# Smaller pieces and a new common order of turns in a two-set decoder layer

## The diff under test

The estimates (`time_table`, the `t_...` functions and the values behind `yield`) are dropped; the strings give the whole order. Pieces are smaller. On TensorE gate and up are two pieces, a down product and an output product are two halves each, the mixer's front is four pieces and its back two, and scores and head outputs are pieces of their own. On ScalarE the two tanh of the recurrence and the two copies of the short convolution are separate, and VectorE's copies and layer-norm steps are split likewise. All four strings are new. The banks are still taken in rotation from six, and a ring buffer is still released at its last use. Of the strings only the last lines are shown here.

```diff
 TURNS = {
     "tensor": turns(
...
-        "b2abababa5ba4ba3bababa3b2ab3a3b6abababab2ab2ab2aba2b3aba2baba2bababa3b5ab3a2b3ababababababababababababababababababababababababab4"),
+        "a13b2a4ba14b4ab12ab13ama2b3m8abamama9m2a3b5ab7a7b3a4bab6a4bab3a2b3a6b4a7babab6a10b3ab4ab3ab3a5b4a2baba3b4aba4b4a2bab3ab2a2ba3b3a4b3a2ba2ba"
...
+        "2b2ab6a25b23a12b3aba3bab5ab3a7b3aba9b2a8b3ab3a5b9aba5b10aba2ba3b2a5ba2bab16ab2a8b4a5ba2b2ab10a4b3a4b5a11b3a2ba2bab2ab3a5b5a4bab3a8b8a6b3a2"
...
+        "b10a6baba2b5a2ba3b3a2b3a2b6a6b7a6b2ab2ab2abab2ab"),
...
     "vector": turns(
...
-        "abababababababababababababababab4a8b8"),
+        "2b2dc3df3dc4d3cda2d3ad2a5da4fa6d3a3dab3ab20a16b8a4b8a4b8a16b5ab3a2b4ab4a2b5a5ba2b5aba3b4a3babab4aba3b6a4b"),
...
 def in_turn(engine, **streams):
 
-    due = {k: next(g, None) for k, g in streams.items()}
-    for k in TURNS.get(engine, ""):
-        assert due[k] is not None, (engine, k)
-        due[k] = next(streams[k], None)
-    while any(d is not None for d in due.values()):
-        k = min((d, k) for k, d in due.items() if d is not None)[1]
-        due[k] = next(streams[k], None)
+    for g in streams.values():
+        next(g, None)
+    for k in TURNS[engine]:
+        next(streams[k], None)
+    for k, g in streams.items():
+        assert next(g, "end") == "end", (engine, k)
...
                     h_group(si, tag, g, b[:, :n], sv[:, 0], n, j == 0).then_inc(*pe_ffn.up("gate", si, tag, sid, j))
+                    yield
                     b = bank(("up", si, tag, sid, j), dve_ffn, "mul", si, tag, sid, j)
...
-                    group(b[:, :n], pairs).then_inc(*pe_norm.up("y", si, tag, sid, d))
-                    freed((sid, si, tag, "dn", d), [(si, tag, "wd", i) for i in wd_slabs(d)], pe_norm)
+                    for half in range(2):
+                        if half:
+                            yield
+                        for k in range(11 * half, 11 * half + 11):
+                            ins = pe.matmul(b[:, :n], *pairs[k], start=(k == 0), stop=(k == NFC - 1))
+                    ins.then_inc(*pe_norm.up("y", si, tag, sid, d))
+                    slabs.done(pe, [(si, tag, "wd", i) for i in wd_slabs(d)], pe_norm, "y", si, tag, sid, d)
...
-                svA = slab(si, "mx", "za", c)[:, :].rearrange("p (s k f) -> p s k f", s=2, k=8)
                 if c:
                     pe.wait_ge(*act_mix("tanh", si, sid, c - 1))
                 h_group(si, "mx", g, ps[g.stat][:, :n], svB[:, 1], n, c == 0).then_inc(*pe_mix.up("z6", si, sid, c))
+                yield
                 b = bank(("z5", si, sid, c), dve_mix, "glu", si, sid, c)
                 h_group(si, "mx", g, b[:, :n], svB[:, 0], n, False).then_inc(*pe_mix.up("z5", si, sid, c))
+                slabs.done(pe, [(si, "mx", "zb", c)], pe_mix, "z5", si, sid, c)
+                yield
+                svA = slab(si, "mx", "za", c)[:, :].rearrange("p (s k f) -> p s k f", s=2, k=8)
...
                 act.activation(out=g.r32[:, :n], in_=ps[bank_of["lr", si, sid, c]][:, :n], func=AF.Tanh, bias=hb[:, 0, c:c + 1], scale=0.5).then_inc(
                     *act_mix.up("tr", si, sid, c))
+                yield
+                tables(GELU, SILU)
                 act.wait_ge(*pe_mix("li", si, sid, c))
...
                         dve.tensor_tensor(out=cg, in0=cg, in1=for_groups(mean, jn), op=ALU.subtract).then_inc(*dve_mix.up("t0", si, sid, d))
+                        yield
                         if d == 0:
                             dve.wait_ge(*act_norm("lnrstd", si, "ln", sid))
```

More of the change, by code:

```diff
@@ L114, with __init__, begin, wait @@
     tensor_tensor_scan = preload_act_table_set = memset = reciprocal = dma_start = wait_ge = then_inc = op
+class Slabs:
+    def __init__(self, arrived):
+        self.arrived, self.order, self.number, self.free = arrived, [], {}, {}
+    def begin(self):
+        self.order, self.number = [], {}
+    def wait(self, engine, n):
+        engine.wait_ge(self.arrived[n % NRING].sem, 16 * (n // NRING + 1))
+    def use(self, pe, key):
+        if key not in self.number:
+            n = self.number[key] = len(self.order)
+            self.order.append(key)
+            self.wait(pe, n)
+        return self.number[key] % NRING
+    def done(self, pe, keys, sig, *event):
+        for key in keys:
+            self.free[self.number[key]] = (sig, event)
+class Banks:
+    def __init__(self):
+        self.of = {}
+        self.begin()
+    def begin(self):
+        self.turn, self.gone = {}, {}
+    def take(self, pe, name, pool, sig, *event):
+        n = self.turn.get(pool, 0)
+        self.turn[pool] = n + 1
+        b = pool[n % len(pool)]
+        if b in self.gone:
+            pe.wait_ge(*self.gone[b][0](*self.gone[b][1]))
+        self.gone[b] = (sig, event)
+        self.of[name] = b
+        return b
+class Tables:
+    def __init__(self):
+        self.now = None
+    def need(self, act, *fits):
+        if self.now not in fits:
+            self.now = fits[0]
+            act.preload_act_table_set(fits[0])
 class Half:
@@ L128, in n_out @@
     return PROMPT[sid][si] + NS * (sid == "b" and (si == S_IN and tag in ("f0", "mx") or si == S_OUT and tag in ("at", "f1")))
[L131 to L140, removed]
 def wd_slabs(d):
     return list(range(22 * d // 16, (22 * d + 21) // 16 + 1))
[L147 to L205, removed]
@@ L208, in memory_units @@
[L208 to L223, removed]
@@ L226, in last_use @@
[L226 to L249, removed]
-            key, us, slabs, gap, after = units[s][pos[s]]
-            if any(k not in at for k, _ in after):
-                continue
-            when = max([before[s] + gap] + [at[k][1] + g for k, g in after])
-            n = len(number)
-            ok = True
-            for sl in slabs:
-                if sl in number:
-                    when = max(when, avail[number[sl]])
-                else:
-                    if n - NRING >= 0 and n - NRING not in free:
-                        ok = False
-                        break
-                    when = max(when, free.get(n - NRING, 0.0) + 5.0, (avail[-1] if avail else 8.0) + 3.3 * (n - len(number) + 1))
-                    n += 1
-            if ok:
-                ready[s] = when
-        assert ready, (pos, t)
-        now = [s for s in ready if ready[s] <= t]
-        if not now:
-            t = min(ready.values())
-            continue
-        if "m" in now or "s" in now:
-            s = "m" if "m" in now else "s"
-        elif len(now) == 2:
-            s = "a" if ahead["a"] - ahead["b"] < LAG else "b"
-        else:
-            s = now[0]
-        key, us, slabs, gap, after = units[s][pos[s]]
-        for sl in slabs:
-            if sl not in number:
-                n = number[sl] = len(number)
-                avail.append(max(free.get(n - NRING, 0.0) + 5.0, (avail[-1] if avail else 8.0) + 3.3))
-        at[key] = (t, t + us)
-        t += us
-        before[s] = t
-        for sl in slabs:
-            if last[sl] == key:
-                free[number[sl]] = t
-        if s in ahead:
-            ahead[s] += nominal[pos[s]]
-        pos[s] += 1
-    return at, last
@@ L350, in build_program @@
     o_cc_s_new = dout("o_cc_s_new", [128, 8 * NREQ * 8])
-    at, last = time_table()
-    def start(*key):
-        return at[key][0]
-    def end(*key):
-        return at[key][1]
-    known = {}
-    def t_tail(sid, si, c):
-        key = ("tail", sid, si, c)
-        if key not in known:
-            t = at[sid, si, "mx", "bk", c][1]
-            known[key] = max(t, t_exp(sid, si, c - 1) + 5.5) if c else t
-        return known[key]
-    def t_exp(sid, si, c):
-        t = t_tail(sid, si, c) + 1.2
-        if sid == "a":
-            mine = at[sid, si, "mx", "bk", c][1]
-            near = [k for k in range(8) if 0.0 < at["b", si, "mx", "bk", k][1] - mine < PAIR]
-            if near:
-                return max(t, t_tail("b", si, near[0]) + 1.15)
-        return t
-    def t_gelu(sid, si, c):
-        t = at[sid, si, "mx", "fr", c][1]
-        return max(t, t_exp(sid, si, c - 2) + 5.5) if c >= 2 else t
-    def t_xc(sid, si, c):
-        t = at[sid, si, "mx", "bk", c][0] + 0.6
-        return max(t, t_tail(sid, si, c - 1) + 2.1) if c else t
     with ExitStack() as st:
@@ L520, in tensor_program @@
         def tensor_program(pe):
-            del slab_order[:]
-            number = {}
-            turn = {"n": 0}
-            gone = [None] * NROT
+            slabs.begin()
+            banks.begin()
             def slab(*key):
-                if key not in number:
-                    n = number[key] = len(slab_order)
-                    slab_order.append(key)
-                    pe.wait_ge(slab_in[n % NRING].sem, 16 * (n // NRING + 1))
-                return ring[number[key] % NRING]
-            def freed(unit, keys, sig):
-                for key in keys:
-                    if last[key] == unit:
-                        slab_free[number[key]] = (sig.sem, sig.count)
```

(99 more changed lines are left out.)

162 lines of the change are left out of this document (83 added, 79 removed).

## The computation

```python
def decoder_layer(x, conv4_buf, lru_h0, conv31_buf, mem_k, mem_v, p):
    x = x + FFN_RES * rmsnorm(swiglu(rmsnorm(x, p['g_ff1_pre']), p['ff1_w_gate'], p['ff1_w_up'], p['ff1_w_down']), p['g_ff1_post'])
    mix, new_conv4, new_h, new_conv31 = token_mixer(rmsnorm(x, p['g_mix_pre']), conv4_buf, lru_h0, conv31_buf, p)
    x = x + rmsnorm(mix, p['g_mix_post'])
    x = x + rmsnorm(memory_attention(rmsnorm(x, p['g_mem_pre']), mem_k, mem_v, p['w_q'], p['w_o']), p['g_mem_post'])
    x = x + FFN_RES * rmsnorm(swiglu(rmsnorm(x, p['g_ff2_pre']), p['ff2_w_gate'], p['ff2_w_up'], p['ff2_w_down']), p['g_ff2_post'])
    return x, new_conv4, new_h, new_conv31
```

## Baseline

| what | value |
|---|---|
| median of 3 runs | 2114.24 us |
| profiled execution: its own time, its span | 2119.7 us, 2118.2 us |
| spans of the eight cores | 2091.9 to 2118.2 us |
| TensorE busy | 1876.0 us, 89% |
| ScalarE busy | 1053.3 us, 50% |
| VectorE busy | 884.9 us, 42% |
| mean granted clock of TensorE, slowest core | 0.939 |
| ScalarE table loads | 167, 214.3 us |

### Profiler output for the unedited kernel

How to read it: one execution, slowest core, us unless ns; L and a number is a source line. 1 busy time by engine, 2 the same in 40 slices (tenths; PEclk the granted TensorE clock), 3 DMA queues, 4 the chain that set the end, 5 groups by cost and what they waited for, 6 DMA issues and landing times.

```text
span 2118.2 us, 41690 instructions; the slowest of 8 cores (2091.9 to 2118.2 us)
## 1 busy us (share of the span) xinstructions
PE 1876.0 (89%) x14742; PEld 1211.8 (57%) x14744; DVE 884.9 (42%) x1989; ACT 1053.3 (50%) x2001; POOL 220.9 (10%) x421
## 2 busy tenths in 40 slices
PE   6999898769989989988859899999999885999996
PEld 3555565555657756757646556655655554655663
DVE  2220466774342052056674342043126677445213
ACT  2322468985642232256786631242145898665122
POOL 1101111100111120001110000000110110000100
PEclk9999999979989989999969999999998997999998
DMA  9698556634499999648764544566663674424641
GB/s 183 108 185 134 85 94 124 119 61 80 103 171 171 162 168 182 111 80 133 128 110 81 127 83 75 91 125 129 115 106 49 109 125 90 80 41 80 101 70 68
DMA packets 78072, 234.91 MB, mean 111 GB/s; under 512 B 8080, under 2 KB 25360, under 8 KB 77456
## 3 DMA queue, kind: packets, MB, share of 16 engines
q0 software_dynamic: 60048, 208.53, 58.1%
q1 hardware_dynamic: 17824, 23.71, 3.9%
HBM read 428.78 MB, written 13.38 MB: 209 GB/s over the span
## 4 chain that ended last, share of the span: by engine, by line
PE 67%; DVE 13%; ACT 8%; issue 6%; DMA 4%; DVEq 0%; POOL 0%; ACTq 0%; SPq 0%; POOLq 0%
PE ps L553 55%; PE ps L722 5%; ACT L855 2%; PE ps L659 2%; DMA ring<-wgu 2%; PE ps L575 2%; DVE x_b L1137 2%; DVE yg_b L1135 1%; DVE yg_a L1118 1%; PE ps L568 1%; DMA ring<-taps 1%; PE ps L647 1%; PE ps L636 1%; DVE x_a L1137 1%; DVE yg_a L1135 1%
## 5 line engine op out<-in xcount | busy, mean ns | idle before, releaser
L553 PE MATMUL ps<-yg_a,ring 128*128 128x384 bf16 x2976 | 523.4, 334 | 18.4 <-ACT TX_b L926 10.0
L553 PE MATMUL ps<-yg_b,ring 128*128 128x384 bf16 (+1 forms) x2976 | 456.5, 310 | 8.9 <-ACT TX_a L926 8.7
L553 PEld LDWEIGHTS ps<-yg_a,ring 128*128 128x128 bf16 x2976 | 295.5, 100 | 222.9 <-issue 44.4
L553 PEld LDWEIGHTS ps<-yg_b,ring 128*128 128x128 bf16 x2976 | 290.9, 98 | 153.7 <-issue 13.2
L553 PE MATMUL ps<-big_a,ring 128*128 128x384 bf16 x1248 | 215.8, 327 | 4.0 <-DVE big_a L1334 2.1
L855 ACT ACT_TABLE_LOAD x167 | 214.3, 1283 | 4.0 <-PEq L310 1.1
L553 PE MATMUL ps<-big_b,ring 128*128 128x384 bf16 (+2 forms) x1504 | 201.7, 285 | 6.4 <-DMA ring<-kTs 3.2
L1147 DVE TENSOR_TENSOR big_b<-Cp_b,ps 128x384 bf16<-128x384 f32 (+1 forms) x132 | 67.3, 510 | 311.1 <-PE ps L553 302.7
L907 ACT ACTIVATE Cp_a<-ps 128x384 f32<-128x384 f32 x132 | 64.8, 491 | 247.1 <-PE ps L553 233.5
L1147 DVE TENSOR_TENSOR big_a<-Cp_a,ps 128x384 bf16<-128x384 f32 x132 | 72.6, 554 | 244.1 <-PE ps L553 243.3
L553 PEld LDWEIGHTS ps<-big_a,ring 128*128 128x128 bf16 x1248 | 121.6, 98 | 83.9 <-issue 7.1
(11 more groups left out here) (265 smaller groups left out, 2424.2 us busy)
## 6 DMA issues: line engine op xcount, KB each, us to landing
ring<-wgu POOLq DMA_DIRECT2D x132, 512.0 KB, 9.9
ring<-wd POOLq DMA_DIRECT2D x66, 512.0 KB, 6.8
ring<-win POOLq DMA_DIRECT2D x48, 512.0 KB, 9.1
ring<-taps POOLq DMA_DIRECT2D x48, 512.0 KB, 8.8
ring<-wout POOLq DMA_DIRECT2D x24, 512.0 KB, 9.9
ring<-kTs POOLq DMA_DIRECT2D x16, 512.0 KB, 8.1
ring<-vs POOLq DMA_DIRECT2D x16, 512.0 KB, 10.4
ring<-taps POOLq DMA_DIRECT2D x24, 256.0 KB, 8.2
```

What stands on the lines that cost most here:

```text
L553: ins = pe.matmul(out, l, m, start=(k == 0), stop=(k == n - 1))
```

## Timing with the edit

Run time went down by 4.0%.

The changed kernel takes 2032.92 us (median of 10 runs) against 2117.08 us before, a ratio of 0.960 (95% interval 0.959 to 0.961): 84 us less. Some runs of either kernel fell in a state in which a die's clock is lower; ratios and profiles here leave them out.

The account below looks back on a forecast made before the run. TensorE was taken to bound the kernel, its matmuls unchanged, so only idle time and clock could move. Terms -23, -18, -8, -6 and +8 us summed to -47 us, giving 2068 us, range 2000 to 2135.

Parts of the forecast that it names:

- Where: Whole kernel: idle time, 242 us of the span, can be won in the mixer, nothing in the feed-forward stages.
- Layer-norm stretches: Three mixer layer-norm stretches: a third of about 70 us of TensorE idle time goes, -23 us.
- Chunk stretches: Six chunk stretches of the mixer: a third of some 55 us of TensorE idle time goes, -18 us.
- Waits for the squares: TensorE's waits for the squares, 20.8 us and the like for set a, lose about -8 us.
- Less time at a low clock: TensorE: less time after idling at a low clock gives about -6 us.
- The tail: Kernel's end: both sets close together, eight VectorE pairs (9.2 us) no longer overlapped with TensorE, up to +8 us.
- The way to a slower kernel: Fixed orders: engines wait behind late inputs, 40 us lost over some 130 set changes, 2145 us; slower's chance 0.21.

## Afterwards

### Why the direction was right and the size too small

The main cause of the 84 us is that TensorE's turns in the mixer are parted, together with orders of the engines made for it. A front's four products and a back's two convolutions no longer run in one block, so results that ScalarE or VectorE stand for come earlier, and TensorE in turn waits less for them. With 38 of the 45 parted fronts and backs joined again and nothing else changed, the kernel took 2084.8 us, 52 us more than the changed one, and set a's three mixers were 53 us longer. With all other pieces of three engines joined instead, it took 2038.4 us, 5 us more. How one block costs time was seen in one chunk of the kernel with joined fronts and backs: ScalarE stood 3.7 us for set b's short convolution behind a's whole front, VectorE 3.1 us for ScalarE, and TensorE 1.9 us for VectorE. In the changed kernel none of the three waits was there. That the other chunks lose their time in the same way was not looked at.

Parted pieces without the new orders bring little: the new code with the old order of turns took 11 us less than the kernel before, and its earlier return of slabs is all that is new in it. Nor does the 52 us tell what the best order of whole pieces would reach: where whole pieces stood was taken from their first or last part, and no order was made anew for them.

The forecast was 2068 us, 46 us below the 2114.24 us that it started from and 49 us below 2117.08 us; it came to 2032.9 us, 84 us less, within the range of 2000 to 2135. Step by step:

- **Where: right in the main.** The forecast placed idle time to be won in the mixer and none in the feed-forward stretches. 79 of the profile's 87 us came in the three mixers of set a, 53 us of them idle time. The stages of set a between them gave 21 us too, 6 of them idle time, and the last stage with its tail took 12 us more. The full feed-forward stretches stayed at 328 products in 53 us and clock 1.00.
- **Layer-norm stretches, -23 us: wrong.** A third of their idle time was to go by filling waits. From the last convolution of a to b's last layer-norm result, the three passes took 69, 77 and 75 us before and 68, 74 and 76 us after, and their idle time went from 75.9 to 67.4 us, 8.5 us less. TensorE's waits for set a's SiLU pieces went from 44.0 to 37.7 us only. ScalarE was busy for 63 and 67 us of the stretches of passes 1 and 2 before, and for 65 and 66 us after. The likely reading is that ScalarE bounds them and the other set too has no products ready; no run tests it.
- **Chunk stretches, -18 us: mis-sized.** These go from set a's last normed input to its last convolution result, ahead of the layer norm. They shrank by 51 us (16, 16 and 19). The 55 us of idle time that the forecast took there were 57.9 us, but not a third of it went but 40 us: 24.2, 15.1 and 18.6 us became 11.9, 2.8 and 2.8 us. There ScalarE was busy for 126 of 169, 86 of 127 and 114 of 147 us, against 63 of 77 and 67 of 75 us in the layer-norm stretches. So it was less of a bound and late at single points; the forecast took the same third for both kinds of stretch.
- **Waits for the squares, -8 us: right.** TensorE's waits for the squares of both sets, 40.0 us, are 28.9 us after. What these 11 us gave in time no run shows by itself.
- **Less time at a low clock, -6 us: mis-sized.** The same products took 1876.0 us of busy time before and 1834.7 us after, 41 us less. In the kernel before, the 36 products of a long convolution took 3.04 us at a granted clock of 0.50 after a wait of 2.0 us, and 1.71 us at 1.00 in the changed kernel where no wait stood before them. In the chunk stretch of pass 1 the granted clock rose from 0.94 to 0.98. Over the whole trace TensorE was busy at the lower clock for 166.7 us before and for 103.5 us after; as 0.50 is half of 1.00, half of the difference, 32 us, is an estimate of what the clock gave back. The other 9 us are open: ends of products are modelled in the trace, and short groups overlap differently in another order.
- **The tail, +8 us: right in kind, too small.** Both sets now close together, with 16 pairs of VectorE's operations after the last product instead of 8. From the last product's end to the end of the span it is 33.4 us instead of 18.2 us (2031.2 - 1997.75, 2118.2 - 2100.0): 15 us given back, more than the forecast's bound of 9. VectorE's closing started 4.0 us after the last product instead of 1.4 (2001.75 - 1997.75, 2101.41 - 2100.0), as ScalarE's table load of 1.28 us and its steps for both sets now stand there. The pairs took 18.2 us against 9.1, and the closing stores, issued after them, end 11.3 us after the last pair instead of 7.6 (five small ones go out at 1.27 to 2.02 us each instead of 0.47 to 1.25).
- **What the forecast left out.** The new code hands back a weight slab in the mixer's front after two products instead of four; that a slab is "still released at its last use", as the description of the change says, does not hold for the first slab of a front in the kernel before, which was kept to the end of the four products. With the old order of turns in the new code, which keeps every instruction in its old place, the kernel took 0.9946 of the time before, 11 us less. The forecast also said that the change removes no work from ScalarE, but its new order needs 36 table loads fewer, 46 us of its time. With them taken out of the kernel before, by 18 moves in ScalarE's order alone, it took 12 us less. With 30 loads put back into the changed kernel it took 14 to 20 us more in its profiled run, of 38 us of loading; another run was slower still, so that size is not settled. So the loads matter about as much as the slabs or somewhat more, and neither is the main cause.
- **The way to a slower kernel**, engines standing behind late pieces in longer runs of one set, did not show. It took 0.3 us in each of some 130 changes of set, a figure that no run shows, and its 2145 us lay outside the stated range. TensorE's waits outside the mixers grew nowhere by more than 4 us in a stage but the last, whose tail is counted above.

Added up, the parts are 80 to 88 us: 52 (parted fronts and backs), 11 (slabs), 12 to 20 (loads) and 5 (other pieces). That this is near 84 us is no proof, as they were measured in different surroundings. Joining all pieces cost 64 to 71 us where its two halves cost 52 and 5, so they strengthen each other.

On the table loads, the Trainium skill (ScalarE: Activation LUTs, "What ACT_TABLE_LOAD costs") gives about 1283 ns for the load and about 1380 ns of drain for every switch to a different set of functions. The load is 1283 ns here too. A drain of that length does not show where ScalarE's work was back to back: at the end of the changed kernel one operation ends at 1997.75 us, the load starts at 1997.78 us, and the next operation starts at 1999.07 us. The measurement decides. The 36 loads taken out of the kernel before lowered ScalarE's busy time by 46.3 us, 1.29 us each.

### What to carry to other kernels

When two independent sets share an engine with fixed orders, look stage by stage whether the other engines are a bound or only late at points: here 40 of 58 us of idle time of the second kind went when the turns were cut small and ordered anew, and 8 of 76 us of the first. Cut first where another engine stands for a result inside a long block; here 38 groups carried 52 us and 101 groups of TensorE, with 59 of the other two engines, 5 us. Count a microsecond of TensorE's idle time taken out of a stretch with short waits for more than one, because products after a wait ran at the lower clock too. When an elementwise tail follows, ending the last stage's sets one after the other left 18.2 us behind the last product, and ending them together 33.4 us; whether 15 us can be won back by that order alone was not tried.

### What the runs showed of the hardware

The same 36 small products took 1.71 us at a granted clock of 1.00, 2.63 us at 0.60 after waits of 1.9 and 1.05 us, and 3.04 us at 0.50 after a wait of 2.0 us, so the granted clock of a stretch with short waits is worth a look even if its busy share is near 90%. Over the whole kernel, 46 us less of idle time went with 41 us less of busy time for the same products. At the end, with both sets' large stores issued close together, the five small stores behind them took 1.27 to 2.02 us each to issue; with the first large store issued 9.7 us earlier they took 0.47 to 1.25 us.
